# First gather of a mixture of experts put ahead of the pass count, scatter put between the gate and up products, last down units loaded as half units

### What is the reference?

```python
def hier_moe(h, router_group, router_expert, w_gate, w_up, w_down):
    ...
    e_logits = jnp.take_along_axis(e_logits_all, g[:, None, None], axis=1)[:, 0]
    top_v, top_e = lax.top_k(e_logits, EXPERTS_PER_TOKEN)
    weight = p_group * jax.nn.softmax(top_v, axis=-1)
    ...
    def run(args):
        e, toks = args
        xc = t[toks]
        hid = jax.nn.silu(xc @ w_gate[e]) * (xc @ w_up[e])
        return hid @ w_down[e]
    ...
    y = jnp.zeros((N, D), t.dtype).at[slot_tok].add((out * slot_w[:, None]).astype(t.dtype))
```

### What does the change do?

Four things are done:

- The selections of quads 0 and 1, the first gather and its scaling run ahead of the loop over passes. The selections stand ahead of the computation of the pass count. For this the loop prepares quad 0 and 1 of the next pass in its last two turns, also when no pass follows. The gather's target is quad `q + 1` for all 8 turns.
- Inside a turn the scatter of the quad before and the turned selection stand between the gate and up products; so does the next gather from turn 2 on. In turns 0 and 1 that gather stands behind the up product. The gate product waits for each half of the gathered rows by itself.
- The last four down units of each half of the pass are loaded as eight half units: columns 0 to 511 of all four, then columns 512 to 1023 of all four. The last turn runs its down product and its scatter half by half.
- Behind the loop, ScalarE sums the squares of x between its two first weight copies, and VectorE does its first weight subtraction after the copies of x.

```diff
+        def late(m):
+            return m >= PER_HALF - QUAD
...
+            def expert_unit(m, half=None, part=None):
...
-                sp.dma_start(e_view(m), src).then_inc(e_full(m), 16)
+                dst = e_view(m)
+                if part is not None:
+                    src, dst = (cols(a, 2)[:, :, 512 * part:512 * part + 512] for a in (src, dst))
+                sp.dma_start(dst, src).then_inc(second_half_full if part else e_full(m), 16)
...
                 for m in range(PER_HALF):
                     sp.wait_ge(used_e, i * PER_HALF + (e_user_before(m) + 1))
-                    expert_unit(m, i % 2)
+                    expert_unit(m, i % 2, 0 if late(m) else None)
+                second_halves(i % 2)
...
                     hb, ob = banks[6 + q % 2], banks[7 - q % 2]
+                    act.wait_ge(selT_ps, r * QUADS + (q + 1))
+                    act.activation(selwT_q, ob[:, 256:512], ACT.Copy).then_inc(selq_ready, 1)
                     act.wait_ge(used_e, r * PER_PASS + (q * PER_QUAD + 2 * QUAD))
                     act.activation(hid, hb[:, 0:HIDDEN], ACT.Silu).then_inc(silu_ready, 1)
-                    act.wait_ge(selT_ps, r * QUADS + (q + 1))
-                    act.activation(selwT_q, ob[:, 256:512], ACT.Copy).then_inc(selq_ready, 1)
...
             hi(0)
+            squares(2)
             act.wait_ge(used_e, last_pass + last_user(HI_SLOTS[1]))
             hi(1)
-            squares(2, (0,))
-            squares(2, (1,))
...
+            chosen(0)
+            chosen(1)
             link(dve.tensor_scalar(cpass, C("passes"), cmax[:, 0:1], None, ALU.is_lt))
...
             dve.tensor_copy(counts_i[:, 1:2], cpass[:, 0:1]).then_inc(npass_ready, 1)
+            gathered(0)
+            weighted(0)
             dve.wait_ge(npass_ready, 1)
...
                     dve.tensor_tensor(hid, hb[:, HIDDEN:2 * HIDDEN], hid, ALU.mult).then_inc(hid_ready, 1)
-                    if q + 1 < QUADS:
-                        gathered(q + 1)
                     dve.wait_ge(hidT_ps, r * QUADS + (q + 1))
                     dve.tensor_copy(hidT, cols(ob[:, 0:256], 2)).then_inc(hidT_ready, 1)
-                    if q + 1 < QUADS:
-                        weighted(q + 1)
-                    if q + 2 < QUADS:
-                        chosen(q + 2)
+                    gathered(q + 1, r)
+                    weighted(q + 1, r)
                     if q + 2 == QUADS:
                         dve.wait_ge(sel_ready, (r + 1) * QUADS)
                         dve.tensor_scalar(rk, rk, -float(SLOTS), None, ALU.add).then_inc(pass_step, 1)
+                        dve.wait_ge(pass_step, r + 1)
+                    chosen(q + 2, r)
                     dve.wait_ge(used_e, r * PER_PASS + (q + 1) * PER_QUAD)
                     dve.tensor_copy(dn[:, 512:1024], hb[:, :]).then_inc(dn1_ready, 1)
...
-            lo(0)
-            dve.wait_ge(scatter_ps, npass * QUADS)
             for half in range(2):
+                dve.wait_ge(scatter_ps, npass * (2 * QUADS) + half)
                 for t in range(TT):
                     dve.tensor_copy(x[:, t, 512 * half:512 * half + 512], banks[2 * t + half][:, :])\
                        .then_inc(x_ready, 1)
...
+            lo(0)
             norm(2)
...
+            gather(0)
             pe.wait_ge(npass_ready, 1)
             npass = pe.value_load(counts_i[0:1, 0:1], min_val=1, max_val=S // SLOTS)
...
-                gather(0)
                 for q in range(QUADS):
-                    gate_up(q)
+                    gate_or_up(q, 0)
                     if q:
                         scatter(q - 1)
                     turn_selection(q)
+                    if q >= 2:
+                        gather(q + 1, r)
+                    gate_or_up(q, 1)
+                    if q < 2:
+                        gather(q + 1, r)
+                    turn_hidden(q)
                     if q + 1 < QUADS:
-                        gather(q + 1)
-                    turn_hidden(q)
-                    down(q)
-                scatter(QUADS - 1)
+                        down(q)
+                for half in range(2):
+                    down(QUADS - 1, (half,))
+                    scatter(QUADS - 1, (half,))
```

More of the change, by code:

```diff
@@ L298, in two_blocks @@
         full_b = [sem(f"full_b{i}") for i in range(SHORT)]
+        second_half_full = sem("second_half_full")
         used_a, used_e, used_b = map(sem, ("used_a", "used_e", "used_b"))
@@ L316, in two_blocks @@
             "dn0_ready", "dn1_ready", "selq_ready", "scatter_ps"))
-        dt_ps, dt_dve, dt_act, a_ready, dtA_ready, cum_ps = map(sem, (
-            "dt_ps", "dt_dve", "dt_act", "a_ready", "dtA_ready", "cum_ps"))
+        dt_ps, dt_dve, dt_act, dtA_ready, cum_ps = map(sem, (
+            "dt_ps", "dt_dve", "dt_act", "dtA_ready", "cum_ps"))
         acum_ready, decay_ready, conv_done, xc_ready, z_ready = map(sem, (
@@ L521, in _, with second_halves @@
                 sp.dma_start(cols(ring[:, a_slot(n), :], 4), units_a[n]).then_inc(full_a[a_slot(n)], 16)
-            def expert_unit(m, half=None):
+            def expert_unit(m, half=None, part=None):
                 v, e = EXPERT_UNITS[m]
                 src = v[e] if half is None else v[bass.ds(half * (EXPERTS // 2) + e, 1)].rearrange("e p n -> (e p) n")
-                sp.dma_start(e_view(m), src).then_inc(e_full(m), 16)
+                dst = e_view(m)
+                if part is not None:
+                    src, dst = (cols(a, 2)[:, :, 512 * part:512 * part + 512] for a in (src, dst))
+                sp.dma_start(dst, src).then_inc(second_half_full if part else e_full(m), 16)
+            def second_halves(half=None):
+                for m in range(PER_HALF - QUAD, PER_HALF):
+                    expert_unit(m, half, 1)
             for n in range(N_HOMES):
@@ L546, in _ @@
                 sp.wait_ge(used_e, e_user_before(m) + 1)
-                expert_unit(m)
+                expert_unit(m, part=0 if late(m) else None)
+            second_halves()
             sp.wait_ge(npass_ready, 1)
@@ L735, in _ @@
             act.wait_ge(small_loaded, 16 * SMALL_LOADS)
+            act.wait_ge(sel_ready, npass * QUADS + 2)
             act.activation(wdt_hi, wdt[:, :, :], ACT.Copy).then_inc(dt_act, 1)
@@ L746, in _ @@
             hi(2, 3)
-            act.activation(negA, headp[:, 1, :], ACT.Exp).then_inc(a_ready, 1)
+            act.activation(negA, headp[:, 1, :], ACT.Exp).then_inc(dt_act, 1)
             act.wait_ge(dt_dve, 2)
@@ L1249, in _, with chosen, gathered, weighted @@
             link(dve.tensor_reduce(cmax, banks[5][:, 64:96], AX.X, ALU.max))
+            def chosen(q, r=None):
+                if q >= 2:
+                    dve.wait_ge(selT_ps, r * QUADS + (q - 1))
+                n = q % QUADS
+                for t in range(TT):
+                    ins = dve.tensor_tensor(cols(sel[:, q % 2, t, :], QUAD), repeat(iota32, QUAD),
+                                            over(rk[:, t, QUAD * n:QUAD * n + QUAD], SLOTS), ALU.is_equal)
+                ins.then_inc(sel_ready, 1)
+            def gathered(q, r=None):
+                for b in range(2):
+                    dve.wait_ge(gather_ps, 2 * q + b + 1 if r is None else r * (2 * QUADS) + (2 * q + b + 1))
+                    dve.tensor_tensor(xg[:, 4 * b:4 * b + 4, :], cols(banks[4 + b][:, :], 4),
+                                      over(g2[:, 4 * b:4 * b + 4], P), ALU.mult).then_inc(xg_ready, 1)
+            def weighted(q, r=None):
+                dve.wait_ge(gather_ps, 2 * q + 2 if r is None else r * (2 * QUADS) + (2 * q + 2))
+                n = q % QUADS
+                for t in range(TT):
+                    v = cols(sel[:, q % 2, t, :], QUAD)
+                    ins = dve.tensor_tensor(v, v, over(wsel[:, t, QUAD * n:QUAD * n + QUAD], SLOTS), ALU.mult)
+                ins.then_inc(selw_ready, 1)
+            chosen(0)
+            chosen(1)
             link(dve.tensor_scalar(cpass, C("passes"), cmax[:, 0:1], None, ALU.is_lt))
@@ L1255, in _ @@
             dve.tensor_copy(counts_i[:, 1:2], cpass[:, 0:1]).then_inc(npass_ready, 1)
+            gathered(0)
+            weighted(0)
             dve.wait_ge(npass_ready, 1)
             npass = dve.value_load(counts_i[0:1, 0:1], min_val=1, max_val=S // SLOTS)
-            dve.sem_inc(pass_step, 1)
             with dve.Fori(0, npass) as r:
[L1263 to L1291, removed]
                 for q in range(QUADS):
@@ L1306, in _ @@
                         dve.tensor_scalar(rk, rk, -float(SLOTS), None, ALU.add).then_inc(pass_step, 1)
+                        dve.wait_ge(pass_step, r + 1)
+                    chosen(q + 2, r)
                     dve.wait_ge(used_e, r * PER_PASS + (q + 1) * PER_QUAD)
                     dve.tensor_copy(dn[:, 512:1024], hb[:, :]).then_inc(dn1_ready, 1)
+            dve.wait_ge(xg_ready, npass * (2 * QUADS) + 2)
             dve.memset(wdt_split[:, KT, :].bitcast(F32), 0.0)
@@ L1347, in _ @@
```

(47 more changed lines are left out.)

### Where does the old version spend its time?

One profiled execution on the slowest core, in us unless ns is written; L12 is line 12 of the kernel. 1 busy time (PEld: TensorE's weight loads), 2 busy tenths in 40 slices (PEclk: granted clock), 3 DMA queues, 4 the chain that ended last, 5 costly groups with the idle time before them and its releaser, 6 DMA issues.

```text
span 887.7 us, 11777 instructions
## 1 busy us (share of the span) xinstructions
PE 784.9 (88%) x4774; PEld 600.5 (68%) x4774; DVE 428.2 (48%) x714; ACT 338.8 (38%) x510; POOL 100.3 (11%) x118
## 2 busy tenths in 40 slices
PE   2899999979996977786999899779998999898997
PEld 2688677856553442336999788668876887677775
DVE  2667255462111110126777655756549645455452
ACT  3555235210000000024555655525346445746331
POOL 0042100000000000000000265540000404000000
PEclk9899769989999888987999999959999999897999
DMA  8786700976999999993544422205544555111201
GB/s 307 195 301 242 280 0 17 424 318 284 421 419 421 420 422 419 421 400 116 184 162 172 149 96 95 95 1 187 186 164 139 190 190 189 48 48 48 86 10 47
DMA packets 63351, 184.49 MB, mean 208 GB/s; under 512 B 10452, under 2 KB 12738, under 8 KB 51010
## 3 DMA queue, kind: packets, MB, share of 16 engines
q1 hardware_dynamic: 62734, 183.39, 54.6%
q10 hardware_dynamic: 564, 0.36, 0.1%
HBM read 182.67 MB, written 1.07 MB: 207 GB/s over the span
## 4 chain that ended last, share of the span: by engine, by line
PE 68%; DMA 13%; DVE 9%; ACT 5%; POOL 3%; issue 2%; SPq 1%; DVEq 0%; POOLq 0%; ACTq 0%
PE bank L1570 10%; PE bank L1571 10%; PE bank L1572 10%; DMA ring<-in_w_up 6%; DMA arena<-in_w_up 6%; PE bank L1745 5%; PE bank L1833 3%; PE bank L1834 3%; PE bank L1649 3%; PE bank L1835 3%; DVE ring_r L1042 2%; PE bank L2001 2%; PE bank L1730 2%; PE bank L1785 2%; PE bank L1756 2%
## 5 line engine op out<-in xcount | busy, mean ns | idle before, releaser
L1042 DVE TENSOR_TENSOR ring_r<-ring,ring_r 128x2048 fp32r<-128x2048 f32 x72 | 165.8, 2321 | 44.0 <-ACT ring_r L610 43.9
L1570 PE MATMUL bank<-ring_r 128*128 128x512 f32 x352 | 143.1, 407 | 11.5 <-DVE hT_r L1051 6.8
L610 ACT ACTIVATE ring_r<-ring 128x2048 fp32r<-128x2048 f32 x72 | 136.6, 1913 | 40.2 <-PE bank L1572 36.6
L1571 PE MATMUL bank<-ring_r 128*128 128x512 f32 x352 | 139.3, 396 | 0.0
L1572 PE MATMUL bank<-ring_r,hT_r 128*128 128x512 f32 x352 | 139.1, 395 | 0.0
L1745 PE MATMUL bank<-ring,arena 128*32 128x256 f32 x640 | 72.6, 435 | 22.5 <-DMA ring<-in_w_up 14.3
L1570 PEld LDWEIGHTS bank<-ring_r 128*128 128x128 f32 x352 | 67.5, 192 | 27.7 <-issue 8.9
L1572 PEld LDWEIGHTS bank<-ring_r,hT_r 128*128 128x128 f32 x352 | 67.5, 192 | 14.7
L1571 PEld LDWEIGHTS bank<-ring_r 128*128 128x128 f32 x352 | 67.6, 192 | 13.8 <-issue 0.5
L1745 PEld LDWEIGHTS bank<-ring,arena 128*32 128x32 f32 x640 | 35.4, 125 | 45.7 <-DMA ring<-in_w_up 19.9
L1833 PE MATMUL bank<-ring_r 128*128 128x256 f32 x192 | 54.8, 285 | 0.1
(11 more groups left out here) (288 smaller groups left out, 1379.1 us busy)
## 6 DMA issues: line engine op xcount, KB each, us to landing
ring<-in_w_up SPq DMA_DIRECT2D x28, 1024.0 KB, 26.6
arena<-in_w_gate SPq DMA_DIRECT2D x20, 1024.0 KB, 24.7
ring<-in_m_in SPq DMA_DIRECT2D x20, 1024.0 KB, 7.4
arena<-in_w_down SPq DMA_DIRECT2D x16, 1024.0 KB, 22.9
ring<-in_w_in SPq DMA_DIRECT2D x12, 1024.0 KB, 7.7
ring<-in_w_gate SPq DMA_DIRECT2D x12, 1024.0 KB, 26.0
ring<-in_w_down SPq DMA_DIRECT2D x8, 1024.0 KB, 26.0
ring<-in_m_out SPq DMA_DIRECT2D x8, 1024.0 KB, 5.0
```

Source lines behind the costliest of these rows:

```text
L610: act.activation(w_hi(h, of), ring[:, of.slot(of.split[h]), :], ACT.Copy).then_inc(w_hi_ready, 1)
L1042: dve.tensor_tensor(ring_r[:, slot, :], ring[:, slot, :], w_hi(h, of).bitcast(F32), ALU.subtract)\
L1570: pe.matmul(banks[bank0 + t][:, :], a, wh[:, k, :], start=kt == 0, stop=False)
L1571: pe.matmul(banks[bank0 + t][:, :], a, wl[:, k, :], start=False, stop=False)
```

### What were the times without the change?

| | |
|---|---|
| median of 3 runs | 887.02 us (886.06 to 911.5) |
| profiled execution: time, span | 889.45 us, 887.7 us |
| TensorE (PE) busy | 784.9 us, 88% |
| VectorE (DVE) busy | 428.2 us, 48% |
| ScalarE (ACT) busy | 338.8 us, 38% |
| expert loop, first gather to last scatter | 195.45 to 397.75 us |
| DMA | 184.49 MB, mean 208 GB/s |
| chain that ended last | PE 68%, DMA 13%, DVE 9%, ACT 5% |

### Faster or slower?

Run time stayed within half a per cent, down by 0.46%.

The changed kernel takes 884.82 us (median of 20 runs, 882.18 to 889.54), against 889.22 us for the kernel before in the same series. The ratio is 0.9954, with a 95% interval of 0.9936 to 0.9971: between 2.6 and 5.7 us less, 4.1 us by the ratio.

What follows compares the result with a forecast made beforehand. It took the loads of the expert weights, about 421 GB/s, to bound the kernel where the change acts. 2.5 us at the start and 3.0 at the end made 5.5 us less: 881.5 us, range 878.5 to 886.0.

Steps and rivals of the forecast that it cites:

- 2.5 at the start: Start of the expert loop: first selection 2.05 us earlier, no 0.86 us wait for second-half rows, about 0.4 us given back.
- 3.0 at the end of the loop: Last turn of the expert loop: 3.4 us from reordering, less 0.8 for a copy, plus 0.4 from earlier copies of x.
- the start's mechanism: Before the first gate product: selection need not wait for the pass count, nor the product for the second half of gathered rows.
- 0.4 us set aside for reading the pass count: At the start: the later read of the pass count may take back about 0.4 us of the gain.
- The 3.4 us: Last turn: scatter and turned selection fall into the up product's wait for loads, so the down product starts about 3.4 us sooner.
- A gather that nobody needs in the last turn hides in the same wait: Last turn, before the up product: the surplus gather fits into the wait for loads and so costs nothing.
- The 0.8 us: Last down product and scatter, interleaved by halves: a copy of the first half costs about 0.8 us.
- The 0.4 us: End of the loop: copies of x start earlier, which VectorE uses only in part, some 0.4 us gained.
- The slower rival: Loop's end: half units, delayed up products and extra gather stall loads about 10 us; 892 us. Chance 0.01 for over 2% slower.

### Why was the prediction right in its sum and wrong in its split?

The prediction was 881.5 us from a base of 887.0, 5.5 us less: 2.5 at the start, 3.0 at the end of the loop. Measured were 4.1 us less (2.6 to 5.7). The time was in the range; the account of the end was wrong. That the total came out near is in part luck: the 3.0 us of the end did not come, and the range allowed anything from 1.0 to 8.5 us less. The 884.82 us measured stand above the 881.5 forecast mostly since the kernel before itself came to 889.22 us in the longer series, not 887.02.

**The main cause: the first gate product begins earlier.** The loads of the expert weights stand still until the first gate product frees its homes: 0 GB/s from 202 to 204 us in the kernel before, and 0 from 194 to 196 us in the changed one, where 389 GB/s flow again by 200 to 202 us. In the kernel before the first gather begins 2.81 us after the maximum of the ranks, in the changed kernel 0.87 us; and the gate product waits 0.86 us behind the gather for the second half of the gathered rows before, and not at all after. Together that is 2.8 us of waits, shown in the traces. Whatever moves this product moves the whole stream: when the first gather was done three times, the last gate units still landed 168.5 us after the first gate product (168.7 in the changed kernel), and the time rose by 6.9 us. Undoing only the start took 0.37% (3.3 us, about 1 to 5.5) of the gain away; doing only the start brought 1.5 us (interval: 0.9 more than before to 3.9 less), and all of the rest without the start 0.8 us (2.4 less to 0.8 more). The times do not fix the worth of the start more closely than that, and 2.8 us agrees with both.

**Right: the start's mechanism, and its size for the waits.** It was put at 2.5 us, with 0.4 us set aside for reading the pass count. That read did not show on the path: the first gate product begins as the gather ends.

**Not foreseen: the clock of the first gather.** The profiles of the kernel before and the changed one differ by 4.5 us at the start and not 2.8, since the gather took 5.48 us at a granted clock of 0.69 before and 3.81 us at 1.00 after. With the same code up to that point, 1.68 to 1.69 us idle before it each time, it took 3.81, 3.81, 5.14, 5.19 and 6.75 us in five profiles; at a clock of 0.54 the longest, near the lower level of 1.2 of 2.4 GHz. In that profile the clock stood at 0.50 through nearly all of the gather and at 0.98 to 1.00 in the products right behind it. With the old start it took 5.48 and 5.46 us. "TensorE: Matmul & The Clock Gate" of the Trainium skill, in "What's actually happening", says that a throttled clock is the default state and that activity releases it. The trace agrees: 0.50 behind a wait, and 0.98 to 1.00 once TensorE had been busy with the gather. Whether the shorter idle time (1.7 us in place of 3.6) makes the high clock likelier is not settled by so few profiles.

**Wrong: "the end gains 3.4 - 0.8 + 0.4 = 3.0 us".** From the first gate product to the end of the last scatter it is 195.97 us before and 196.54 us after. The forecast was that the last down product starts 3.4 us sooner, that running it and the last scatter by halves costs 0.8 us, and that copying x earlier brings 0.4 us. Each of the three came out otherwise.

- The 3.4 us became 1.5. Behind the last up product the down product does begin 3.3 us sooner (2.0 us after its end, in place of 5.3). But the up product itself begins 181.5 us after the first gate product, in place of 177.9, since scatter (3.63 us) and a gather (3.57 us) for a pass that never comes now both stand ahead of it. "A gather that nobody needs in the last turn hides in the same wait" was the false sentence: the two do not both fit between the landing of the last gate and up units. Without that gather the last up product began 2.6 us sooner and waited for loads again; the last scatter ended 2.1 us sooner, and the kernel took 0.17% less than the changed one, which is within the noise. Of the 3.6 us lost, 1.7 came back by the clock: with no wait ahead of it the up product took 3.71 us at 1.00, where it took 5.43 us at 0.66 before.
- The 0.8 us became 2.1. From the start of the last down product to the end of the last scatter it is 7.3 us in one piece before and 9.4 us by halves. Both scatter halves now wait for a copy of the down product (0.7 us each), and before neither wait was on the path. Against the 1.5 us this is the whole 0.6 us that the stretch lost. The new order with the last down product and scatter in one piece was not run.
- The 0.4 us became nothing, for a reason of its own (below).

The sum also left out that the loads set a floor. The last down product before began 188.7 us after the first gate product (390.46 - 201.78), and with whole units in the new order the last down unit landed after 187.7 us. With all its units landed it could have started 1 us sooner, not 3.4, however early its input was ready. Half units let the first half start earlier, but they load at 387 GB/s in place of 421 and the last lands after 189.6 us. (The prediction read about 421 GB/s in every slice up to 400 us; the last of these slices has 400.) Loading whole units in the changed kernel cost 0.8 us by the ratios, which is within the noise, and 0.55 us in the trace: the half units are worth little, and the times do not show that they are worth anything.

Even without the needless gather the end gains only 1.5 us on the kernel before (194.44 against 195.97).

**Missed: the stage behind the loop moves within itself.** Summing the squares by halves while the scatter still runs brings the last square to 2.1 us behind the last scatter, from 3.3 us: 1.2 us, and 0.4 were forecast. But the weight subtraction that was moved behind the copies of x now runs beside GpSimd's first step of the norm, which takes 1.47 us in place of 0.19. The two cancel. "SBUF — State Buffer" of the Trainium skill, in "Who interferes with whom", says that a VectorE instruction with two SBUF inputs contends with a GpSimd instruction that reads SBUF. The traces agree: the step ended 0.06 us after the subtraction in each of the five profiles that have the two side by side (394.77 and 394.71 us in the changed kernel's), also in the one where it began later behind the subtraction's start and so took only 1.25 us, and with the subtraction moved away it took 0.19 us. The time did not fall for it, since the subtraction then delayed the first product of the next stage by as much.

**The slower rival**, a stream that stalls for about 10 us and a time of 892 us, did not come. Its mechanism, shorter runs that load slower, is there with 1.75 us (four units in halves take 10.8 us in place of 10.0, twice in a pass).

**Open.** The waits at the start (2.8 us) and a rest that is level within some tenths make about 3 us; measured are 4.1, with 2.6 to 5.7. The difference is inside the interval. The clock can account for more than that: the first gather took 3.81 to 6.75 us, the last product of the loop that waits for its loads 5.14 to 6.51 us in six profiles (5.43 before, 5.34 in the changed kernel), and the code behind the norm, where it is the same, 480.6 to 486.1 us. Whether the change shifts these, or they only vary, was not shown.

### What carries over to other kernels?

Where a queue of loads is full and waits for the first consumer, that consumer's start moves everything behind it, and here it was worth more than the new order of the loop: take from its path what the loop's bookkeeping put there. Before counting a gain at the end of a load-bound loop, work out when the last load lands and what must follow it, since that is the floor. Work placed "in a wait" must be shorter than the wait; splitting a product and its consumer into halves puts the copies between them on the path; and when two traces differ, measure from the last point that both reach in the same way, because the stretch ahead can differ by about as much as the change brings (here 2.7 us), and look at more than one profile of the stretch behind.

### What did the runs show that was not expected?

- The same 32 matmuls took 3.81 to 6.75 us from one kernel's profile to the next, by the granted clock alone (1.00 to 0.54).
- The code behind the norm, the same in seven kernels, took 480.6 to 486.1 us in their profiles, a spread wider than the 4.1 us of the change.
- Half units, with 2 KB for each run of a row in place of the whole 8 KB, moved at 386 to 387 GB/s, whole units at 421. The loads of `m_in`, whose rows are also 2 KB, run at 386 as well.
- A GpSimd step on 128x2 elements, 0.19 us long alone, did not end before a VectorE subtraction of 2.29 us on quite other data had ended.
